# Decoder trunk on 8 cores: loads of the merge and of the up pass's end sent at other points of the order

## The edit

The sample states start one "d" step earlier, after (1, 1), and the sample norm after (2, 1). On SyncE the loads of units 2 and 3 are issued one and two steps earlier, and the sample unit's are split: two at (2, 1), two at (2, 4) behind the stores of what they read, which go out at (2, 3). On GpSimd the eleven loads of up weights get a table of their own. At the end of the up pass w_gate, g_even, g_odd and g_smp are loaded earlier, the latter two behind waits for TensorE; fnw stays.

```diff
@@ -59,8 +59,8 @@
 TILES = {0: 4, 1: 4, 2: 4, 3: 4, "s": 1}
 
 
-T_AT = {(1, 2): 0, (1, 3): 2, (1, 4): 4, (1, 5): 6, (1, 6): 8, (1, 7): 10, (2, 0): 12, (2, 1): 14}
-Q_AT = ("d", 2, 2)
+T_AT = {(1, 1): 0, (1, 2): 2, (1, 3): 4, (1, 4): 6, (1, 5): 8, (1, 6): 10, (1, 7): 12, (2, 0): 14}
+Q_AT = ("d", 2, 1)
 
 
 def merge_steps():
@@ -3969,7 +3969,7 @@
             if (u, i) in T_AT and k == "d":
                 state(T_AT[u, i])
                 state(T_AT[u, i] + 1)
-            if s == ("d", 2, 3):
+            if s == ("d", 2, 2):
                 e.wait_ge(pe_q, 1)
                 e.activation(out=s_rs, in_=ps[m_bank("q", "s", 0, "q")][:, 0:P], func=AF.Ln, scale=1.0 / 512,
                              bias=epsc[:, 1:2]).then_inc(act_q, 1)
@@ -4059,6 +4059,9 @@
                 owed.append(n)
         scaled()
 
+    UP_AT = {("d", 1, 3): 9, ("d", 1, 6): 10, ("d", 2, 4): 0, ("d", 2, 5): 1, ("d", 2, 6): 2, ("d", 2, 7): 3,
+             ("d", "s", 1): 4, ("d", "s", 3): 5, ("d", "s", 5): 6, ("d", "s", 7): 7, ("d", 3, 0): 8}
+
     def pool_merge(e):
         def load_up(j):
             n = 16 + j
@@ -4100,19 +4103,17 @@
                     e.wait_ge(pe_out, 2 * RN[("r", UNITS[UI[u] - 2], TILES[UNITS[UI[u] - 2]] - 1)] + 2)
                 e.tensor_tensor(out=m_out_v(u)[:, i, :], in0=m_ta[n % 2][:, 0:nt], in1=m_tb[n % 2][:, 0:nt],
                                 op=ALU.add).then_inc(pool_m_m, 1)
-                if s == ("d", 2, 5):
+                if s == ("d", 2, 4):
                     e.wait_ge(act_q, 3)
                     for k_ in range(4):
                         e.wait_ge(st_s0[k_], 32)
                     e.wait_ge(st_rs[0], RSS_AT)
                     e.wait_ge(st_oa[0], OAS_AT)
-                if u == 2 and i >= 5:
-                    load_up(i - 5)
-                if u == "s":
-                    load_up(i + 3)
+                if s in UP_AT:
+                    load_up(UP_AT[s])
                 if u in (1, 2) and (u, i) in T_AT and T_AT[u, i] % 4 == 2 and T_AT[u, i] < 12:
                     values(T_AT[u, i] // 4 + 1)
-                if s == ("d", 1, 1):
+                if s == ("d", 1, 0):
                     values(0)
             if k == "t":
                 t = 4 * u + i
@@ -4139,13 +4140,13 @@
     def sp_merge(e):
         owed = []
 
-        def load_unit(u):
-            (x, a, b, f), nt = m_in[UI[u] % 2], TILES[u] * P
-            ld, val = m_load(u)
-            e.dma_start(out=x[:, 0:8 * nt], in_={0: d_xn0, 1: d_xn1, 2: d_xn2, 3: d_xn3, "s": d_xns}[u]).then_inc(ld[0], 16)
-            e.dma_start(out=a[:, 0:4 * nt], in_={0: d_oa0, 1: d_oa1, 2: d_oa2, 3: d_oa3, "s": d_oas}[u]).then_inc(ld[1], 16)
-            e.dma_start(out=f[:, 0:nt], in_={0: d_rs0, 1: d_rs1, 2: d_rs2, 3: d_rs3, "s": d_rss}[u]).then_inc(ld[2], 16)
-            e.dma_start(out=b[:, 0:4 * nt], in_={0: d_ob0, 1: d_ob1, 2: d_ob2, 3: d_ob3, "s": d_obs}[u]).then_inc(ld[3], 16)
+        def load_unit(u, parts=(0, 1, 2, 3)):
+            nt = TILES[u] * P
+            (x, a, b, f), (ld, val) = m_in[UI[u] % 2], m_load(u)
+            dst = x[:, 0:8 * nt], a[:, 0:4 * nt], f[:, 0:nt], b[:, 0:4 * nt]
+            src = {2: (d_xn2, d_oa2, d_rs2, d_ob2), 3: (d_xn3, d_oa3, d_rs3, d_ob3), "s": (d_xns, d_oas, d_rss, d_obs)}[u]
+            for k in parts:
+                e.dma_start(out=dst[k], in_=src[k]).then_inc(ld[k], 16)
 
         def load_x(n):
             e.dma_start(out=m_x[n % 4], in_=rows(xp, xs, *TILE_OF[n])).then_inc(ld_x[n % 4], 16)
@@ -4170,18 +4171,19 @@
             load_s0(m)
         for s in STEPS:
             k, u, i = s
-            if k == "d" and i == (4 if u == 2 else 2) and 1 <= UI[u] <= 3:
-                nxt = UNITS[UI[u] + 1]
-                n = DN[("d", UNITS[UI[u] - 1], 7)]
+            if s in (("d", 1, 1), ("d", 2, 1), ("d", "s", 0)):
+                n = DN[s] - i - 1
                 e.wait_ge(pe_branch, 2 * n + 2)
                 e.wait_ge(dve_m_ta, 2 * n + 2)
-                if nxt == "s":
-                    e.wait_ge(act_q, 3)
-                    e.dma_start(out=d_rss, in_=s_rs).then_inc(st_rs[0], 16)
-                    e.dma_start(out=d_oas, in_=s_oa).then_inc(st_oa[0], 16)
-                    e.wait_ge(st_rs[0], RSS_AT)
-                    e.wait_ge(st_oa[0], OAS_AT)
-                load_unit(nxt)
+                load_unit(UNITS[UI[u] + 1], (0, 3) if u == 2 else (0, 1, 2, 3))
+            if s == ("d", 2, 3):
+                e.wait_ge(act_q, 3)
+                e.dma_start(out=d_rss, in_=s_rs).then_inc(st_rs[0], 16)
+                e.dma_start(out=d_oas, in_=s_oa).then_inc(st_oa[0], 16)
+            if s == ("d", 2, 4):
+                e.wait_ge(st_rs[0], RSS_AT)
+                e.wait_ge(st_oa[0], OAS_AT)
+                load_unit("s", (1, 2))
             if s == ("r", 3, 0):
                 e.wait_ge(pe_branch, 80)
                 load_x2(e, 0, d_x2[0], r_x2[0], ld_x2[0])
@@ -4429,8 +4431,8 @@
             if q == 2 and j < 6:
                 k0, k1 = 4 * j, min(NJ, 4 * j + 4)
                 load_w(38 + j, w_down_v[:, k0:k1, :], w_dn[:, k0:k1, :])
-            if (q, j) == (3, 12):
-                e.wait_ge(pe_up, UN[3, 10, 1] + 1)
+            if (q, j) == (3, 5):
+                e.wait_ge(pe_up, UN[3, 3, 1] + 1)
                 load_w(44, w_gate_v, w_pg)
         e.wait_ge(pe_up, UN[3, NJ - 1, 1] + 1)
         load_w(45, w_proj_v, w_pp)
@@ -4452,14 +4454,18 @@
                 e.dma_start(out=d_g["s"], in_=r_gs).then_inc(st_gs, 16)
                 e.wait_ge(act_up, UN[2, NJ - 1, "s"] + 1)
                 e.dma_start(out=o_cs, in_=r_co).then_inc(st_o[0], 16)
-            if (q, j) == (3, 15):
+            if (q, j) == (3, 11):
                 for b in range(6):
                     load_g(e, 0, b)
-            if (q, j) == (3, 19):
+            if (q, j) == (3, 16):
+                e.wait_ge(pe_up, UN[q, j, 1] + 1)
                 for b in range(6):
                     load_g(e, 1, b)
+            if (q, j) == (3, 18):
+                e.wait_ge(pe_up, UN[q, j, 1] + 1)
                 e.wait_ge(st_gs, ST_GS)
                 e.dma_start(out=g_smp, in_=d_g["s"]).then_inc(ld_gs, 16)
+            if (q, j) == (3, 19):
                 e.dma_start(out=fnw, in_=v_fnw.partition_broadcast(P)).then_inc(ld_fnw, 16)
             if (q, j) == (3, 20):
                 e.wait_ge(pe_up, UN[q, j, 1] + 1)
```

## The program it belongs to

```python
xn = rmsnorm(x, norm_mix_w); z = xn @ w_in          # q, f, i, og, u, v, g_a, g_b
o_a = rmsnorm(hgrn2(q, 1 - fg, i, log(fg), s_hgrn) * sigmoid(og), hgrn_norm_w)   # also a new state
o_b = gelu(u) * (tril(w_s) @ layernorm(gelu(v)) + b_s)
mix = (sigmoid(g_a) * (o_a @ w_a_out) + sigmoid(g_b) * (o_b @ w_b_out)) @ w_o
h = x + mix
a, b = split(causal_conv3(rmsnorm(h) @ w_up))
h = h + (gelu(a) * b) @ w_down
h = h + sigmoid(rmsnorm(h) @ w_ple_gate) * (p @ w_ple_proj)
y = rmsnorm(h, final_norm_w)
```

## Baseline

| | us |
|---|---|
| timed runs (3) | 1088.68, 1092.25, 1166.07; median 1092.25 |
| profiled execution, slowest core | 1094.77 |
| span in the profile, core 7 | 1093.1 |
| spans of the eight cores | 1082.2 to 1093.1 |
| TensorE busy in the span | 1030.6 (94%) |
| VectorE, ScalarE, GpSimd busy | 664.9, 530.1, 457.5 |
| mean granted TensorE clock, core 7 | 0.983 of full speed |

### One profiled run, no edit

The page is one execution under the profiler, slowest core; times in us unless marked ns, Lnnn a source line. Parts: engine busy times, 40 slices in busy tenths (PEclk is TensorE's granted clock), DMA queues, the critical chain, the costliest instruction groups (busy, mean ns, idle before and its releaser), DMA issues.

```text
span 1093.1 us, 18907 instructions; the slowest of 8 cores (1082.2 to 1093.1 us)
## 1 busy us (share of the span) xinstructions
PE 1030.6 (94%) x5610; PEld 494.1 (45%) x5610; DVE 664.9 (61%) x1116; ACT 530.1 (48%) x1073; POOL 457.5 (42%) x636
## 2 busy tenths in 40 slices
PE   5899999989999999599999999999999599999996
PEld 1354554444444445244444445555444244444442
DVE  4678959674455555244898788888886233333334
ACT  3778687853232322122666667777663122222223
POOL 2426547663355434131543355555433133333332
PEclk9999999999999999899999999999999799999998
DMA  9971254599585469909970217910259637346331
GB/s 173 205 174 71 98 173 148 109 209 188 143 282 199 151 160 211 262 27 225 182 161 39 69 40 130 185 44 31 92 98 276 155 100 207 102 123 186 102 82 58
DMA packets 79491, 154.91 MB, mean 142 GB/s; under 512 B 40096, under 2 KB 47136, under 8 KB 75680
## 3 DMA queue, kind: packets, MB, share of 16 engines
q1 hardware_dynamic: 69744, 115.89, 34.5%
q0 software_dynamic: 9648, 37.82, 21.8%
HBM read 129.65 MB, written 51.10 MB: 165 GB/s over the span
## 4 chain that ended last, share of the span: by engine, by line
PE 73%; DMA 10%; issue 5%; POOL 5%; DVE 3%; ACT 2%; SPq 1%; DVEq 0%; POOLq 0%; ACTq 0%
PE bank L4266 27%; PE bank L4520 12%; PE bank L4534 5%; PE bank L3943 4%; DMA d_x<-arena 3%; PE bank L3879 2%; PE bank L3892 2%; DMA arena<-d_h 2%; PE bank L4262 2%; PE bank L4541 1%; DMA arena<-w_b 1%; DMA arena<-w_fq 1%; PE bank L3899 1%; PE bank L3886 1%; POOL arena L4122 1%
## 5 line engine op out<-in xcount | busy, mean ns | idle before, releaser
L4266 PE MATMUL bank<-arena 128*128 128x512 bf16 x1408 | 307.6, 379 | 0.0
L4266 PEld LDWEIGHTS bank<-arena 128*128 128x128 bf16 x1408 | 136.8, 98 | 160.9 <-issue 0.2
L4409 POOL TENSOR_TENSOR arena<-arena 128x512 bf16<-128x512 f32 x88 | 111.7, 1270 | 165.6 <-ACT arena L4276 160.9
L4292 ACT ACTIVATE arena<-bank,arena 128x512 f32<-128x512 f32 x176 | 135.7, 776 | 74.3 <-PE bank L4266 73.3
L4520 PE MATMUL bank<-arena 128*128 128x512 bf16 x748 | 164.2, 379 | 0.0
L4325 DVE SCALAR_TENSOR_TENSOR arena<-bank,arena 128x511 f32<-128x511 f32 x176 | 131.0, 745 | 47.6 <-ACT arena L4294 47.5
L4332 DVE SCALAR_TENSOR_TENSOR arena<-bank,arena 128x510 f32<-128x510 f32 x176 | 127.8, 740 | 0.0
L4520 PEld LDWEIGHTS bank<-arena 128*128 128x128 bf16 x748 | 73.2, 98 | 88.2
L4671 DVE TENSOR_TENSOR arena<-arena,bank 128x512 f32<-128x512 f32 x34 | 23.2, 686 | 109.0 <-PE bank L4520 90.8
L4605 ACT ACTIVATE arena<-arena 128x1024 f32<-128x1024 f32 x17 | 18.0, 1057 | 116.8 <-DVE arena L4671 116.8
L4534 PE MATMUL bank<-arena 128*128 128x512 bf16 x256 | 62.4, 388 | 12.9 <-DMA arena<-arena 12.9
(11 more groups left out here) (1550 smaller groups left out, 1715.1 us busy)
## 6 DMA issues: line engine op xcount, KB each, us to landing
arena<-w_up POOLq DMA_DIRECT2D x22, 512.0 KB, 11.9
d_g<-arena SPq DMA_DIRECT2D x20, 512.0 KB, 2.8
arena<-d_g SPq DMA_DIRECT2D x20, 512.0 KB, 9.0
arena<-w_in POOLq DMA_DIRECT2D x8, 1024.0 KB, 21.7
arena<-xp SPq DMA_DIRECT2D x16, 512.0 KB, 9.0
d_h<-arena SPq DMA_DIRECT2D x16, 512.0 KB, 6.5
arena<-d_h SPq DMA_DIRECT2D x16, 512.0 KB, 4.4
y_p<-arena SPq DMA_DIRECT2D x15, 512.0 KB, 2.9
```

Source lines behind the costliest of these rows:

```text
L4266: r = e.matmul(b, wv[:, k, a * P:(a + 1) * P], x2v[q % 2][:, k, :], start=k == 0, stop=k == 7)
L4292: e.activation(out=y[:, a * 512:(a + 1) * 512], in_=b, func=AF.Identity, scale=cwc(2, c), bias=cbc(c))
L4409: e.tensor_tensor(out=r_g[t4 % 2][:, (j % 4) * 512:(j % 4 + 1) * 512], in0=y[:, 0:512], in1=y[:, 512:1024], op=ALU.mult).then_inc(pool_g, 1)
```

## Measured

New time over old: 0.9873, so faster.

The changed kernel takes 1075.97 us (median of 4 runs, 1075.64 to 1078.0), the kernel before in the same rounds 1091.0; the ratio is 0.9873 with a 95% interval of 0.9847 to 0.9899, so 13.9 us less (11.0 to 16.7). Forecast were 1076.4 us and 15.8 less. That is under the 2% that the prediction set as its border for "faster", but clear of no change. One of the four runs of the kernel before was in a slow state (1166.07 us); the ratio leaves it out, and the median of the other three is 1089.75. The profiled execution took 1076.27 us, its slowest core is core 2.

What follows compares the result with a forecast made beforehand. TensorE, busy 94% of the span, was taken to bound the kernel, so only its gaps count. Terms 9.5 + 2.4 - 13.5 - 14.2 = -15.8 us from the 1092.25 median gave 1076.4 us, range 1065 to 1090.

Steps and rivals of the forecast that it cites:

- (a): Sample states one step earlier, behind d(1,1): TensorE waits for the state copy, +7.4 plus 2.1 low clock, +9.5 us.
- (b): Sample norm one step earlier, after d(2,1): TensorE waits before the norm's matmul, +2.4 us, at least 0, at most 3.5.
- (c): Merge: unit 2's loads earlier, the sample unit's loads split and its stores one step earlier; nothing waits for them, 0.
- (d): Merge end, unit 3: up-weight loads spread and unit 3's loads issued earlier; 13.5 of 14.8 us lost come back, bounds 6 and 15.
- (e): Down entry: earlier gate and g loads let h land sooner, removing the wait before the first gate; -14.2 us, bounds 10 and 15.2.
- w_pp would be next: Down entry: w_pp's load is what is late next, landing taken as 7 us, 12.6 before; 1.0 us allowed.
- the stall behind d(1, 1): Sign in the merge: TensorE waits 6 to 9 us on ScalarE's state copy, behind it st_h's load, granted clock 0.5 after.
- about 43 forecast: Sign at the merge's end: unit 3's eight steps take about 43 us instead of 56.3, no wait over 2 us from its loads.
- Rival 1: Early sample states in the merge cost little or nothing, slack behind takes up the stall; 1067.0 us, chance 0.16.
- Rival 2: The merge's end isn't relieved, the DMA queue is as full at 434 with the same bytes; 1090 us, chance 0.13.
- Rival 3: Later state loads in the merge land late beside up-weight loads 9 and 10, TensorE waits; 1095.7 us, chance 0.07.

Runs made afterwards that it cites:

- e10: The changed kernel with the merge's first loads reordered: mask, vt, e1, first state part, kh, qt, sc, tg, other parts; 1079.7 us, ratio 0.9866 to the kernel before.
- e1: The changed kernel with the sample states, norm, ScalarE's Ln and values(0) put back one step later; 1067.87 us, ratio 0.9786 to the kernel before.
- e4: The kernel before with only the sample states, norm, ScalarE's Ln and values(0) one step earlier; 1102.63 us, ratio 1.0098.
- e6: e1 with the eleven up-weight loads issued at the steps of the kernel before; 1079.86 us, ratio 0.9869 to the kernel before.
- e2: The kernel before with only the loads at the up pass's end as changed, the merge as before; 1078.62 us, ratio 0.9885.
- e11: e1 with w_gate and g_even early as changed, but g_odd and g_smp again at (3, 19); 1080.06 us, ratio 0.9913 to the kernel before.

## Looking back

### Why the prediction was right

Step by step, on core 2 of the changed profile:

- (a), +9.5 forecast: 5.7 us in two waits, 0.7 of slower products and 1.2 of low clock in r(0, 0), 7.6. The sign, the place and the missing cover were right. Mis-sized was the wait, 7.4 forecast and 5.7 found; low clock and slower products come to 1.9 (2.1 forecast). One link was not named: TensorE waits first for GpSimd's values and their mask (3.8 us) and only 1.9 for the state copy. e10 shows that the state load does not set the stall alone; other loads of the first batch stand right beside it. (The bounds +3.9 and +12 would be 3.4 and 11.6 with the small matmuls taken off.)
- (b), +2.4: 1.8 us, on every core. With (a) it is 9.4 on this core; e1 measured 9.5, e4 10.7.
- (c), 0: no wait for the loads of unit 2 or "s" shows.
- (d), -13.5: 10.8 on core 2, all of the loss on five other cores. e6 puts it down to the up-weight table. The step that missed was about unit 3's loads: I wrote that they go out "ahead of the tile store that they stood behind" and priced their own landing and that of the next tile's store (21 us forecast, 20.5 found), but put the store that they passed at nothing. It took 24.5 us instead of 11.1, ScalarE waited 8.9 us for it, and TensorE 2.1 in unit 3's first step, with low clock behind: this is what is left of the loss on core 2.
- (e), -14.2: no wait on the slowest core, 15.2 by its gap, but e2 alone gives 12.6 with its rounds. One reason is in the kernel before: the wait at the gate was 9.9 to 12.9 us on its eight cores, and the 12.9 of core 7 the longest, so with the 2.3 of low clock the other cores had only 12.2 to 14.1 us to gain. That w_pp would be next held (3.24 us of VectorE's waiting, 0.6 us to spare; core 4 waited 1.0 us), though it took 8.6 us where I estimated 7, and h 9.0 where I had under 8.

By the runs, which time the slowest core of each execution, (a) and (b) cost 9.5 to 10.7 us (forecast 11.9), (d) gives 10.8 (e1 against e2) or 9.1 (e1 against e6; forecast 13.5), and (e) 12.6 (forecast 14.2). Each term was smaller than forecast, and as their signs differ the misses partly cancel. That the sum comes within 1.9 us is partly luck. That the times 1076.4 and 1075.97 agree to 0.4 us is luck too: the forecast started from 1092.25, 2.5 us above the 1089.75 of the rounds.

The terms as found on core 2 sum to 7.6 + 1.8 - 10.8 - 15.2 = -16.6, the rounds gave -13.9; this is one core after against another before, and their merges begin 1.85 us apart, so the difference of the two spans, 18.5 us, holds more than the change. Of what the prediction named as signs, the stall behind d(1, 1) is 5.7 us and not 6 to 9, and unit 3 takes 45.4 us on core 2 and 41.4 to 43.0 on the others (about 43 forecast). Rival 1 fell with e4. Rival 2 fell with unit 3's 45.4 us, and e6 shows what relieved it. Rival 3's late states don't show: no wait over 0.5 us among the later states.

For rival 2 a rule of the Trainium skill had spoken ("DMA: Bandwidth & Descriptors", "Issuing engines are not separate DMA queues"): transfers of both queues run on the same 16 engines and interleave. The trace agrees, as the 156 and 158 packets of the earlier trace rows and the 240 and 231 in e11 were served in the same 5 us. But it didn't decide part (d): the same bytes, spread over more time, were enough.

### What to carry to other kernels

Price a moved step by what it covered: a step pulled ahead of 8.6 us of ready work (297.06 to 305.70 in the earlier trace rows) turned a hidden load into a stall, and undoing it, with the norm's move that hangs on it, made the change worth 23.4 us instead of 13.9. Loads sent from GpSimd close together slow the stores in SyncE's queue: eleven in some 40 us let a store take 36 us, spread over more steps 20 to 25. Look for who waits for the store, not only for the loads, and when a load is moved ahead of a store, price that store too. When several loads stand ahead of the critical one, test them alone and together: here each half of the move was worth 0 to 2 us alone, and both together 12.6.

### What was not expected

That reordering the first loads in one queue (e10) moved the wait to another tile without a change of time beyond the interval, and that SyncE's queue moved 0.21 MB/us in one stretch of e11 and 0.28 in the next, beside nearly the same number of GpSimd's packets (231 and 220). Also that a stall broken by one matmul (3.8 us, then 1.9) dropped the granted clock to 0.50 as the single wait of 7.2 us did.
